# Three products of a chunked recurrence moved between the fourth and the fifth level of a block inverse

## The edit

The list of products and the program of TensorE are reordered alike. The next chunk's `x0` and the turns `tV` and `tK` now come right behind `x4` and ahead of `y5`. Before, `x0` came behind `H` and ahead of `RB0`, and `tV` and `tK` came behind `y6` and ahead of `tB`. No product is added or removed, and the orders in which ScalarE copies out and in which PSUM places are taken follow the list.

```diff
@@ order
-        out += later("L0 L1") + mine("y4 xT3") + past("P1") + mine("x4")
-        out += mine("y5 xT4") + past("H", inv) + later("x0") + mine("RB0", rows) + mine("x5 xT5")
-        return out + mine("S2 y6 tV tK tB z")
+        out += later("L0 L1") + mine("y4 xT3") + past("P1") + mine("x4") + later("x0") + mine("tV tK")
+        out += mine("y5 xT4") + past("H", inv) + mine("RB0", rows) + mine("x5 xT5")
+        return out + mine("S2 y6 tB z")
@@ run_pe
             for l in range(1, 6):
+                if n + 1 < NCH and l == 5:
+                    inverse_first(n + 1)
+                if inv and l == 5:
+                    turn(n, "V")
+                    turn(n, "K")
                 if inv:
                     inverse_y(n, l)
                     inverse_t(n, l - 1)
...
                 if state and inv and l == 5:
                     state_h(n - 1)
-                if n + 1 < NCH and l == 5:
-                    inverse_first(n + 1)
                 if inv and l == 5 and rows:
                     scores(n, "RB", 0)
...
                 key_scores(n, 2)
                 join(n)
-                for x in "VKB":
-                    turn(n, x)
+                turn(n, "B")
                 joined(n)
```

## The computation

```python
def _rwkv7_step(S, inp):
    r, w, k, v, kk, b = inp
    sa = jnp.einsum('bhvk,bhk->bhv', S, kk)
    S = S * w[:, :, None, :] - sa[..., None] * b[:, :, None, :] + v[..., None] * k[:, :, None, :]
    return S, jnp.einsum('bhvk,bhk->bhv', S, r)

def _rwkv_bidir(rin, S0_f, S0_b):
    r, decay, kd, v, kk, bd = rin
    S_f, y_f = lax.scan(_rwkv7_step, S0_f, (r, decay[:, :, 0], kd[:, :, 0], v, kk, bd[:, :, 0]))
    S_b, y_b = lax.scan(_rwkv7_step, S0_b, (r, decay[:, :, 1], kd[:, :, 1], v, kk, bd[:, :, 1]),
                        reverse=True)
    return S_f, S_b, y_f + y_b
```

## Where the time went without the edit

| what | before |
|---|---|
| median of 3 runs | 4231.01 us (4228.14 to 4231.34) |
| profiled execution, span | 4224.4 us |
| TensorE busy over the span | 3971.7 us (94%) |
| mean granted clock of TensorE | 0.982 |
| one chunk, from 2250.18 to 2282.68 us of the span | 32.50 us |
| busy in that chunk: TensorE, VectorE, ScalarE, GpSimd | 31.22, 13.11, 19.65, 12.99 us |
| granted clock in that chunk | 1.00 |

### One profiled run, no edit

How to read it: one execution, slowest core, us unless ns; L and a number is a source line. 1 busy time by engine, 2 the same in 40 slices (tenths; PEclk the granted TensorE clock), 3 DMA queues, 4 the chain that set the end, 5 groups by cost and what they waited for, 6 DMA issues and landing times.

```text
span 4224.4 us, 86296 instructions
## 1 busy us (share of the span) xinstructions
PE 3971.7 (94%) x36672; PEld 2364.7 (56%) x36672; DVE 2271.0 (54%) x3937; ACT 1547.2 (37%) x2591; POOL 763.6 (18%) x953
## 2 busy tenths in 40 slices
PE   8999899899999999999989989899999988998998
PEld 4444875444444444555558876664454437886663
DVE  5773456687343123577544335557678653344556
ACT  2221565200000011233235556663234225556762
POOL 0001311000110000010123332240001114332240
PEclk9999999999999999999999999999999989999999
DMA  4432012344341554344443211222345442222231
GB/s 131 137 111 80 2 71 101 119 145 138 124 155 58 190 184 137 107 170 151 172 140 85 72 53 63 78 82 95 105 162 173 172 150 71 71 60 69 75 103 69
DMA packets 349565, 468.01 MB, mean 111 GB/s; under 512 B 55383, under 2 KB 252791, under 8 KB 348224
## 3 DMA queue, kind: packets, MB, share of 16 engines
q1 hardware_dynamic: 298176, 266.26, 20.5%
q0 software_dynamic: 51008, 196.23, 13.3%
HBM read 328.14 MB, written 147.86 MB: 113 GB/s over the span
## 4 chain that ended last, share of the span: by engine, by line
PE 84%; DVE 6%; ACT 4%; issue 3%; DVEq 1%; DMA 1%; POOL 0%; POOLq 0%; ACTq 0%; SPq 0%
PE psum L492 22%; PE psum L1081 13%; PE psum L708 12%; PE psum L3527 11%; PE psum L2734 5%; PE psum L2750 4%; PE psum L463 3%; PE psum L2720 3%; PE psum L3065 2%; PE psum L2037 1%; ACT arena L2796 1%; PE psum L3569 1%; ACT arena L2817 1%; PE psum L2756 1%; PE psum L433 1%
## 5 line engine op out<-in xcount | busy, mean ns | idle before, releaser
L492 PE MATMUL psum<-arena 128*128 128x512 f32 x2352 | 1030.4, 594 | 8.5 <-DVEq L222 3.6
L492 PEld LDWEIGHTS psum<-arena 128*128 128x128 f32 x2352 | 444.5, 190 | 553.5 <-issue 538.0
L3527 PE MATMUL psum<-arena 64*64 64x64 f32 (+7 forms) x16704 | 539.0, 242 | 58.2 <-issue 33.7
L1081 PE MATMUL psum<-arena 128*128 128x512 f32 x1344 | 583.4, 595 | 9.4 <-DMA arena<-w_down 3.9
L708 PE MATMUL psum<-arena 128*128 128x512 f32 x1232 | 536.7, 596 | 5.9 <-POOLq L222 3.8
L3527 PEld LDWEIGHTS psum<-arena 64*64 64x64 f32 (+2 forms) x16704 | 463.1, 142 | 128.3 <-issue 68.2
L1081 PEld LDWEIGHTS psum<-arena 128*128 128x128 f32 x1344 | 254.6, 191 | 328.3 <-issue 319.2
L708 PEld LDWEIGHTS psum<-arena 128*128 128x128 f32 x1232 | 232.6, 190 | 303.3 <-issue 293.0
L2847 DVE CUSTOM_DVE_ANT_0 arena<-psum,arena 128x512 f32<-128x512 f32 (+3 forms) x532 | 293.4, 591 | 195.1 <-PE psum L2734 189.1
L2796 ACT COPY arena<-psum 128x1024 f32<-128x1024 f32 (+3 forms) x290 | 244.9, 844 | 177.8 <-PE psum L2720 171.6
L2734 PE MATMUL psum<-arena 64*128 64x512 f32 (+3 forms) x1192 | 257.6, 524 | 13.5 <-DVE arena L2847 10.1
(11 more groups left out here) (398 smaller groups left out, 4706.4 us busy)
## 6 DMA issues: line engine op xcount, KB each, us to landing
arena<-w_in SPq DMA_DIRECT2D x86, 512.0 KB, 5.6
proj<-arena SPq DMA_DIRECT2D x172, 256.0 KB, 2.0
arena<-w_mod POOLq DMA_DIRECT2D x24, 1024.0 KB, 5.7
arena<-down_sum SPq DMA_DIRECT2D x40, 512.0 KB, 3.7
arena<-proj POOLq DMA_DIRECT2D x31, 640.0 KB, 5.2
arena<-proj SPq DMA_DIRECT2D x28, 640.0 KB, 7.0
arena<-w_down SPq DMA_DIRECT2D x30, 512.0 KB, 3.8
x_home<-arena POOLq DMA_DIRECT2D x26, 512.0 KB, 3.2
```

The costliest lines, as they stand in the source:

```text
L492: ins = pe.matmul(ps[:, b, :], L[:, k, :], R[:, k, :], start=(p in ("P1", "P5", "P6", "P7") and k == 0), stop=(k == KT // 2 - 1), skip_gro ...
L1081: ins = pe.matmul(self.bank(j, b), self.left(p, j, left, *g)[:, k - g[0], :], R[:, k - k0, :], start=(x in ("P1", "P5", "P6", "P7") and k ...
L3527: return pe.matmul(out, lhsT, rhs, start=first, stop=last, skip_group_check=not (first and last))
```

## Forecast, written ahead of the run

TensorE, busy 31.22 of 32.50 us a chunk, sets the period by its order of work. x5 3.2 us later, less what the turns and x5's copy give back, nets 2.2 us over 18 chunks, 40 us: 4269 us, range 4250 to 4287.

## On the chip

Slower: a run takes 0.89% more time than it did.

| | before | after |
|---|---|---|
| median, four runs each | 4229.58 us | 4266.09 us (4260.59 to 4272.21) |
| ratio | | 1.0089, 95% interval 1.0077 to 1.0101 |
| span of the profiled execution | 4224.4 us | 4258.8 us |

The account below looks back on a forecast made before the run.

Parts of the forecast that it names:

- 2.2 us in each of 18 chunks: Net loss over the chunks with a successor, two layers of ten: 40 us in all.
- a hole of 0.98 us: TensorE's stand before the fifth level's y5, waiting for x4's copy; filling it saves at best about 0.9 us a chunk.
- Z keeps TensorE waiting 1.7 us: At x0's new place: GpSimd finishes Z at 2273.18, x4's matmuls end at 2271.47; TensorE waits 1.7 us instead of 0.98.
- x5 comes 3.2 us later: Counted from x4's end, x5 starts at 6.9 us, where before it started at about 3.7.
- 0.4 for its own copy: Given back because x5's own copy no longer waits behind x0's: about 0.4 us a chunk.
- x5 waits for xT4's copy behind those of x0, tV and tK: ScalarE's copies run in listed order, x0 1.96, tV and tK 0.8 each; xT4's ends at about 6.8 us after x4.
- 0.5 us come back between y6 and z: tV and tK no longer stand there: 0.96 us back, less a wait of about 0.5 for y6's copy.
- The way to a faster kernel: If early copies spared x5 waiting for ScalarE: up to 0.9 us in each of 20 chunks, about 4214 us; faster, chance 0.06.

## Afterwards

### Why the prediction was right, and where its parts were off

The forecast was 4269 us (4250 to 4287), slower; measured were 4266.09 us. Its sum was 2.2 us in each of 18 chunks that have a successor; the profiles show 1.97 us (34.90 us a chunk in place of 32.93, as means of eight).

**The main cause is x0's new place: it stands ahead of the point where GpSimd has finished the next chunk's Z.** TensorE takes its work in the program's order and waits for Z in every chunk with a successor, 14.5 us over nine chunks, 1.61 us each. With x0 taking the unit matrix in place of Z, and all else as in the change, the kernel took 4230.23 us and fell from 1.0089 to 1.0011 of the time before. That is 1.44 us a chunk by the profiles, 1.8 us by the timed runs.

**The second part is the queue of copies on ScalarE.** A product reuses the PSUM place of the one four earlier, and ScalarE empties in the order of the list: x0, tV, tK, xT4. So on TensorE xT4 waits for x0's copy (0.53 us in the chunk shown), H for that of tV (0.24) and RB0 for that of tK (0.23), and x5 comes behind them. With the wait for Z gone, the change still cost 1.06 us a chunk against the kernel with the turns moved alone (33.46 against 32.40 us), 0.83 us by the timed runs. That these copies are the reason is read from the trace: from x0's copy to x5's it was 5.39 to 5.42 us in all eight chunks, with the wait and without it, and 4.61 or 4.62 us with VectorE copying tV and tK, in the three chunks at full clock. What the queue is worth in time is not shown by taking copies off it: that kernel took 4257.06 us (1.0075), because waits for VectorE and stretches of TensorE at half its clock came in their place.

**The turns were a gain when moved alone.** Without x0 beside them they made the kernel 0.22% faster, 0.53 us a chunk: 0.96 us of work fills a hole of 0.98 us, and z, which loses its cover, waits about 0.5 us. Behind x0 they were a loss: with x0 moved alone a chunk took 34.11 us, with the turns as well 34.90. So the split into 1.44 + 1.06 - 0.53 holds for one order of taking the change apart; that it adds up to the 1.97 us is no check, since each term is the difference of two of the same kernels.

Step by step:

- That Z keeps TensorE waiting 1.7 us: right, 1.27 to 1.77 us in the first layer, mean 1.61.
- That x5 comes 3.2 us later, less 0.4 for its own copy, which makes 2.8: slightly too large. x5's copy began 7.62 us after x4's in the mean of eight chunks, where it was 5.08 before, 2.54 us later.
- That it does so because x5 waits for xT4's copy behind those of x0, tV and tK: half right. The copies do run one behind another, but in none of the eight chunks did x5 itself wait. TensorE had lost the time before it, at the PSUM places of xT4, H and RB0.
- That 0.5 us come back between y6 and z: right, from 2.43 to 1.98 us between their starts, as means of eight chunks.
- Not foreseen: y1 of the next chunk now takes the place of S2, which VectorE empties late. From z to the next xT0 it took 1.51 to 1.53 us in five of the eight chunks and 1.21 in the others; before, it was 1.21 to 1.26 in all but one.
- The way to a faster kernel, filling the hole without a late x5, is real for the turns alone. No run shows it with x0: even without a wait for Z the full change left the kernel 0.11% slower.

That the total came as close as 2.2 to 1.97 us is in part luck: the terms as written add up to 2.3 us, those measured come to 2.1 (2.54 less 0.45), and the late S2 was not among them. Where my reasoning fell was in the share of the parts. Before the run without the wait I expected half of the loss back, reading the shift from a single chunk with one of the shorter waits (1.35 us, which is 1.20 us at x5's copy); in the mean of eight chunks the wait cost 1.52 us there (7.62 against 6.10). Between 26 and 33 us for this part stays open.

### What to carry to other kernels

Before work is moved into a hole of an engine that runs in order, look for when each of its inputs is ready: an early place turns the producer's slack into a wait of the whole engine. Then follow the product's way out, since its copy joins a fixed queue and holds its PSUM place, and what comes four products later pays. A move of several things is worth splitting: here one part gained 0.22% when moved alone, and the other hid it. The order in which the parts stand is a further choice; x0 behind the turns, which would leave Z more time, was not run.

### What was not expected of the hardware

Behind some of the longer waits for Z, TensorE ran at half its clock. The timeline of TensorE after the change, and the view by windows around it (stretch and its length, busy us of TensorE, its weight load, VectorE, ScalarE, GpSimd, then granted clock, DMA share, GB/s):

```profile
2312.58 0.59 PE L3569 MATMUL psum<-arena 64*128 64x64 f32 x12 [1.76 <-POOL arena L3485]
2313.01 1.38 PE L3647 MATMUL psum<-arena 64*128 64x64 f32 x24
2314.31 1.56 PE L3527 MATMUL psum<-arena 64*64 64x64 f32 x48
2315.80 0.90 PE L3569 MATMUL psum<-arena 64*128 64x64 f32 x12
```
```profile
2312.58:2314.20 1.62, 1.62 (x36) 1.61 (x36) 0.00 (x0) 0.97 (x3) 0.00 (x0) 0.68 0.84 219
2314.31:2315.87 1.56, 1.56 (x52) 1.44 (x52) 0.00 (x0) 1.52 (x3) 0.00 (x0) 0.50 0.58 153
2318.00:2320.00 2.00, 2.00 (x74) 1.74 (x67) 1.84 (x4) 1.36 (x4) 1.90 (x1) 1.00 0.00 0
```

After a wait of 1.76 us the turns take 1.38 us, y5 1.56 and xT4 0.90, where 0.91, 0.93 and 0.59 us are usual; the granted clock is 0.50 in y5 and whole again by 2318 us. With x0 moved alone, such a stretch, from 2277.61 to 2279.10 us, had a granted clock of 0.50 as well: 1.2 of 2.4 GHz. That TensorE's clock has these two levels and falls to the lower one behind idleness is stated in the Trainium skill ("TensorE: Matmul & The Clock Gate", "What's actually happening"); the trace agrees with its 0.50. It does not follow each such wait: after the change xT4 was slowed in three of the eight chunks, with x0 alone in five, and without the wait for Z in none. In a chunk of the full change with a wait of 1.74 us it was not slowed.

What it cost depends on what else TensorE waits for. With x0 alone, x5's copy began 6.90 or 6.91 us after x4's in the five slowed chunks and 5.94 to 6.19 us in the others, so about 0.7 us each. In the full change it was 7.72 to 7.78 us in the three slowed chunks and 7.70 to 7.73 in three others with as long a wait: there ScalarE's queue set the time, and the slow matmuls only took the place of waits for copies. So a wait put on TensorE can cost more than its length, but in the full change at most 0.08 us of this is seen at x5's copy.
